# A decoder layer's routing stage: the order of TensorE's work among shared products, labels, ranks and slot table

### What is the reference?

```python
def moe(x2d, w_router, router_bias, w_exp_gate, w_exp_up, w_exp_down, w_sh_gate, w_sh_up, w_sh_down):
    scores = jax.nn.sigmoid(jnp.dot(x2d, w_router))
    biased = scores + router_bias
    grp_score = lax.top_k(biased.reshape(T, N_GROUPS, 8), 2)[0].sum(-1)
    _, grp_idx = lax.top_k(grp_score, TOPK_GROUPS)          # 4 of 8 groups
    ...
    _, top_idx = lax.top_k(choice, TOP_K)                   # 8 of 64 experts
    top_w = take(scores, top_idx); top_w = top_w / sum(top_w) * ROUTE_SCALE
    ...
    # each expert: (silu(x @ gate) * (x @ up)) @ down on its tokens, weighted and summed per token
    shared = (jax.nn.silu(x2d @ w_sh_gate) * (x2d @ w_sh_up)) @ w_sh_down
    return routed + shared
```

### Which lines change?

The gate/up product takes a range of its eight chunks. The first three chunks of the third product are issued ahead of the labels' transposes, the other five behind them. The table's transposes move from ahead of the fifth product to behind the ranks.

```diff
-            def gate_up(t):
+            def gate_up(t, k0=0, k1=KC):
                 t0, m = tiles[t]
-                if t >= 2:
+                if t >= 2 and k0 == 0:
                     pe.wait_ge(s["su_ready"], t - 1)
-                for k in range(KC):
+                for k in range(k0, k1):
                     ins = nc.tensor.matmul(g.PS[0:m, 3 + t % 2, :], g.XT[:, k, t0:t0 + m], wgu[:, :, k, :], start=k == 0, stop=k == KC - 1)
-                ins.then_inc(s["gu_done"], 1)
+                if k1 == KC:
+                    ins.then_inc(s["gu_done"], 1)
...
             for t in range(2):
                 gate_up(t)
+            gate_up(2, 0, 3)
             labels()
-            for t in range(2, 4):
-                gate_up(t)
-            table()
+            gate_up(2, 3)
+            gate_up(3)
             gate_up(4)
             ranks()
+            table()
             turned(0)
```

### What does the profiler show before the change?

The page is one execution under the profiler, slowest core; times in us unless marked ns, Lnnn a source line. Parts: engine busy times, 40 slices in busy tenths (PEclk is TensorE's granted clock), DMA queues, the critical chain, the costliest instruction groups (busy, mean ns, idle before and its releaser), DMA issues. The chain is left out here.

```text
span 1737.2 us, 30518 instructions
## 1 busy us (share of the span) xinstructions
PE 1638.4 (94%) x12363; PEld 1306.2 (75%) x12363; DVE 652.9 (38%) x1090; ACT 313.4 (18%) x600; POOL 571.6 (33%) x727
## 2 busy tenths in 40 slices
PE   7999999988869999998999988999999999999994
PEld 6888785546659999887874536888888888888871
DVE  1472003437536765271233564322222222222255
ACT  0010002435431222214000101111111111111122
POOL 3110000320024433000000031766666666666641
PEclk9999998999989999999999989999999999999997
DMA  6576614002020010234953353999999999999986
GB/s 220 188 244 218 199 49 177 12 13 74 25 61 13 13 38 1 56 101 149 365 217 117 127 199 114 366 375 387 381 390 387 381 386 384 371 378 382 385 335 230
DMA packets 116705, 369.41 MB, mean 213 GB/s; under 512 B 19501, under 2 KB 41149, under 8 KB 99596
## 3 DMA queue, kind: packets, MB, share of 16 engines
q1 hardware_dynamic: 94404, 320.52, 50.0%
q0 software_dynamic: 22224, 47.83, 8.0%
HBM read 333.49 MB, written 51.10 MB: 221 GB/s over the span
## 5 line engine op out<-in xcount | busy, mean ns | idle before, releaser
L2355 PE MATMUL PS<-w_gu,moe_xt 128*96 128x128 f32 x2048 | 383.9, 274 | 0.0
L2354 PE MATMUL PS<-moe_xt,w_gu 128*128 128x96 f32 x1920 | 348.3, 263 | 3.5 <-DVE moe_xt L2530 3.5
L2354 PEld LDWEIGHTS PS<-moe_xt,w_gu 128*128 128x128 f32 x1920 | 294.5, 193 | 3.6 <-issue 3.6
L2355 PEld LDWEIGHTS PS<-w_gu,moe_xt 128*96 128x96 f32 x2048 | 254.7, 165 | 0.0
L2271 POOL DMA_INDIRECT scratch_expert_rows<-moe_y,moe_scol x192 | 197.4, 1028 | 127.5 <-issue 52.7
L350 PE MATMUL PS<-XT,in_w 128*128 128x260 f32 x1024 | 229.3, 385 | 4.8 <-PEq L2669 4.8
L350 PEld LDWEIGHTS PS<-XT,in_w 128*128 128x128 f32 x1024 | 194.6, 191 | 37.8 <-issue 8.2
L2264 POOL DMA_INDIRECT rows<-scratch_h,gather_index x180 | 188.0, 1044 | 91.5 <-POOL gather_index L2257 52.8
L2368 PE MATMUL PS<-w_d,moe_ht 128*32 128x256 f32 x3072 | 179.0, 381 | 0.4 <-issue 0.4
L2536 DVE TENSOR_TENSOR moe_h<-moe_sg,PS 96x128 f32<-96x128 f32 x64 | 18.1, 283 | 339.9 <-ACT moe_sgt L2447 339.9
L2368 PEld LDWEIGHTS PS<-w_d,moe_ht 128*32 128x32 f32 x3072 | 93.6, 110 | 61.1 <-issue 0.5
(11 more groups left out here) (463 smaller groups left out, 2040.7 us busy)
## 6 DMA issues: line engine op xcount, KB each, us to landing
w_gu<-in_w_exp_gate SPq DMA_DIRECT2D x64, 1024.0 KB
w_gu<-in_w_exp_up SPq DMA_DIRECT2D x64, 1024.0 KB
w_d<-in_w_exp_down SPq DMA_DIRECT2D x64, 1024.0 KB, 7.4
in_w<-in_w_in SPq DMA_DIRECT2D x16, 1024.0 KB, 6.5
scratch_expert_rows<-br_zero SPq DMA_DIRECT2D x4, 4096.0 KB
OT<-scratch_expert_rows SPq DMA_DIRECT2D x23, 512.0 KB, 7.4
OT<-in_cache_sb_k SPq DMA_DIRECT2D x24, 256.0 KB, 3.2
OT<-in_cache_sb_v SPq DMA_DIRECT2D x24, 256.0 KB, 2.9
```

The costliest lines, as they stand in the source:

```text
L2354: nc.tensor.matmul(col_major, WG[w][:, j, k, P:2 * P], xt[b][:, k, :], start=first, stop=False)
L2355: nc.tensor.matmul(row_major, xt[b][:, k, :], WG[w][:, j, k, 0:P], start=False, stop=False)
```

### How long did it take before?

| | |
|---|---|
| time, median of 3 | 1739.84 us (1738.65 to 1742.14) |
| profiled execution | 1738.89 us, span 1737.2 us |
| TensorE busy over the span | 1638.4 us (94%) |
| VectorE busy over the span | 652.9 us (38%) |
| mean granted TensorE clock | 0.975 |
| routing stage in the span | about 985.7 to 1062.2 us |

### Did it help?

The edit hardly moved the run time (-0.47%).

The changed kernel takes 1733.32 us in the median of nine runs (1729.12 to 1738.05); the kernel before, run beside it, takes 1742.14 us. The ratio is 0.9953, with a 95% interval of 0.9939 to 0.9966: faster by 8.2 us (1742.14 x 0.0047), between 5.9 and 10.6. Five more rounds later gave 1732.24 against 1741.83 us, ratio 0.9951 (0.9936 to 0.9967).

A forecast was written before the change was run, and what follows sets the result against it. TensorE bounds the routing stage by its order, not its work. Filling the waits of 1.72 and 6.45 us and ending the half clock over the fifth product gives 10.5 us: 1739.8 - 10.5 = 1729.3 us, range 1727 to 1732.5 us.

The forecast's parts named there:

- The clock behind the wait: Fifth product, behind the wait for the spread table: full clock once the wait is filled, 7.0 instead of 9.11 us.
- The labels: Labels' transposes behind three eighths of the third product (2.6 us): end near 1003.1 us, ahead of VectorE's 1003.3, no slip.
- one clock for the stage's start: Routing stage's first products: times taken from the trace before, with three eighths of the third product ending at 1002.3 us.
- the forecast 10.5: Turning of the first tile starts at 1027.8 instead of 1038.27 us, 10.5 us earlier; the expert stage moves equally.
- The ranks and down products: Routing stage's end: ranks take 6.1 us, the 0.54 clock behind them stays, down products keep their length; end near 1051.0 us.
- way to no gain: Late gathers for first experts, or half clock over all later down products (some 11 us, 1740 us); within 0.2% 0.04, slower 0.02.
- Slots and gathers: Behind the table's transposes: slots slip 4.6 us to 1029.2 us, GpSimd's last gather issue to about 1047 us, inside the stage.
- VectorE's last chain: Routing stage's end: starts at about 1030.3 instead of 1038.37 us, 8.1 us earlier, ends near 1049.5 us, ahead of TensorE.
- The stage behind: Expert stage after routing: starts its stream by its own products and moves as a whole, 10.5 us earlier.

### Why the gain was right in kind and the time missed

**The cause of the gain.** TensorE issues in program order, and before the change it stood still for VectorE's labels (1.72 us) and for VectorE's sorted table (6.45 us) with ready work behind them. With the table's transposes behind the fifth product and the ranks, VectorE sorts while TensorE multiplies. This was forecast and is shown: with the table moved alone the kernel took 1734.96 against 1741.36 us (ratio 0.9960, 7.0 us faster by it), and with the three eighths alone 1740.68 against 1741.36 us (ratio 1.0001), because the saved time was waited again at the table (8.35 us). So the three eighths paid nothing without the table's move. Whether they pay with it is not resolved by time: the whole change is worth 8.2 us (5.9 to 10.6), the table alone 7.0 (4.2 to 9.6). In the traces with a full-clock start the ranks begin 35.4 us behind the stage's start with the three eighths and the table moved, and 37.3 us with the table alone.

**The clock behind the wait.** Forecast: without the idle time the fifth product takes 7.0 instead of 9.11 us. Shown: with TensorE kept busy by spare products through the wait it took 7.03 us, though the order of the work was that of before. The Trainium skill, page "TensorE: Matmul & The Clock Gate", section on what is actually happening, says the gate has only a half and a full step; the stretches here agree, 0.50 or 1.00 except where they average both.

**The labels.** Forecast: three eighths of the third product push the labels' transposes back to 16.5 us behind the stage's start without delaying VectorE. The changed kernel was traced twice. In the execution whose first products ran at a granted clock of 1.00 the transposes came at 16.4 us (1002.01 - 985.63), as forecast. In the other, with first products at 0.53, they came at 18.3 us (1010.03 - 991.74), and VectorE stood 1.60 us idle for them. Here the forecast failed.

**The step that failed: one clock for the stage's start.** The forecast took over from the one trace of before that the first products run at a granted clock of 1.00. They do so in some executions only. A half-clock start cost the kernel before nothing (stage 76.5 us both ways), since the wait for labels lay behind the products. In the changed kernel nothing is left to take it in: the ranks begin 37.3 instead of 35.4 us behind the stage's start. The stage's gain at a full-clock start, 76.5 - 64.4 = 12.1 us, is above the forecast 10.5, and 8.7 us (76.5 - 67.8) with a half-clock start is below it. The forecast put one number on a quantity that is two. Two more terms were mis-sized by the clock, the ranks with the first down product and the stage behind, as the next paragraphs show.

**The ranks and down products.** Forecast: the 0.54 clock behind the ranks stays, so the ranks take 6.1 us and the first down product of tile 0 keeps its 6.13 us, 12.2 us together. In the traces after, the two took 7.2 and 4.70 us with the half-clock start and 5.9 and 4.79 us with the full-clock start, 11.9 and 10.7 us together. The half clock here lasted 6.7 us in the trace of before (1037.5 to 1044.2) and also with the half-clock start (1033.2 to 1039.9), but 3.4 us with the full-clock start (1027.2 to 1030.6). So about 1.5 us of that trace's gain is a shorter half clock, which the forecast didn't have; one trace doesn't show whether it comes again. The forecast's way to no gain, a half clock over all later down products, didn't come: they ran at 1.00.

**Slots and gathers.** Forecast: 4.6 us later, inside the stage. (By its own times the ready table waits 1027.2 - 1022.5 = 4.7 us, not the 5.2 us that it states; nothing else rests on that.) Shown at the full-clock start: the first gather is issued at 45.1 instead of 40.7 us behind the start, 4.4 later, and the last at 1045.5 us, ahead of the stage's end at 1050.0. All experts from the first activation to the last took 607.2 us, as before.

**VectorE's last chain.** Forecast: it ends 1.5 us ahead of the stage's last copy. At the full-clock start it ended 0.1 us ahead of it (1048.98 and 1049.06 us), so TensorE's part could hardly have given more in that execution.

**The stage behind.** Forecast: the expert stage moves as a whole. Nearly so: from the load of hidden rows to the first expert's activation it took 10.4 us in both traces before and 11.6 and 11.7 us in the two after, where TensorE's granted clock over the first expert's products was 0.70 and 0.69 instead of 0.80. That gives 1.2 and 1.3 us back, which the forecast didn't have. So the two traces after gain 8.7 - 1.2 = 7.5 us and 12.1 - 1.3 = 10.8 us up to there, 9.2 in the mean, against 8.2 us measured. That the second lies near the forecast 10.5 is luck, as its shorter half clock at the ranks and its longer one here nearly cancel. Late gathers don't explain the longer one: with the table moved alone the last gather is issued as late, and the first activation comes after 10.3 us. Why the half clock lasts longer at the first expert stays open.

**The time and its range.** The base of 1739.84 us was the median of three runs; nine runs gave 1742.14. These 2.3 us are the larger part of the miss of 4.0 us (1733.32 - 1729.3). The other 1.7 us are the gain, 8.8 us between the medians (1742.14 - 1733.32) where 10.5 was forecast. A range of 5.5 us was too narrow for kernels whose own runs spread over 9 us.

### What carries over to other kernels?

On an engine that issues in order, put what waits for a slow neighbour behind all work that is ready, and check what ends the next wait: time saved ahead of a wait that another engine ends is waited again (with three eighths of a product moved ahead of the first wait alone, the ratio was 1.0001). A wait also takes in what comes late ahead of it (a half-clock start of the stage cost nothing while the wait for labels stood, and 1.9 us without it); once the wait is filled, every half-clock stretch lies on the path, so price a filled wait at both levels of the clock and widen the range by it. After the change VectorE's last copy ends at 1048.98 us and ScalarE's at 1049.06 us in the trace whose stage starts at the full clock, so more taken from TensorE here would find VectorE at the stage's end.

### What did the runs show of the hardware that was not expected?

The granted clock at one and the same place of identical code differs between executions: the first products of the routing stage ran at 1.00 in five traces and at 0.50 to 0.53 in three. The three stages with a low start began 990.5 to 991.7 us into the span, the five others at 985.6 to 987.8. The Trainium skill, page "TensorE: Matmul & The Clock Gate", section on what is actually happening, says that the number of matmuls at the half clock at a kernel's start varies between runs of one kernel; these traces show the same variation at the start of a stage in the middle of a kernel.

The clock also fell without idle time ahead of it. In the changed kernel's first trace TensorE was busy for 4.10 of the 4.10 us up to 1033.1 us, in the ranks' products of 64 columns, at 1.00, and from there to 1039.8 us, still busy, at 0.50. A half-clock stretch at the ranks or just behind them stands in all eight traces, with and without the wait for the table. Filling the wait took away the half clock behind the wait, but not this one.
